# MLP down product: the third item's sum formed as (A11 - A22) - A21, with A21 + A22 made behind it

## What was changed

One VectorE operation is added to each up step of the first seven rounds, in the sixth of its seven turns (`I_B22`): it writes A11 - A22 into the S2 tile. Behind the last square S2 is then completed by one subtraction of A21 and does not wait for S1. VectorE's order becomes S2, S4, S1, S3; behind an odd step it is S2, S4, low part of S2, S1, low part of S1, S3. ScalarE's order behind an odd step (high part of S2, high part of S1, copies) is not changed; the count that it awaits for S1 becomes the third.

```diff
@@ -342,6 +342,7 @@
         res = [sem("res0"), sem("res1")]
         pre_ready, op_raw, op_hi, op_lo = sem("pre_ready"), sem("op_raw"), sem("op_hi"), sem("op_lo")
         up_in, dn_in = [sem(f"up_in{c}") for c in range(4)], [sem(f"dn_in{c}") for c in range(4)]
+        hid_pre = sem("hid_pre")
         t_ready, copied, summed = sem("t_ready"), sem("copied"), sem("summed")
         sq_ready = sem("sq_ready")
         sq_sum, ms_done, root2, inv_ready = sem("sq_sum"), sem("ms_done"), sem("root2"), sem("inv_ready")
@@ -1188,7 +1189,7 @@
             def hidden_sums_hi(p, names):
 
                 for name in names:
-                    act.wait_ge(hid_sum, 4 * p + ("S1", "S2", "S4", "S3").index(name) + 1)
+                    act.wait_ge(hid_sum, 4 * p + ("S2", "S4", "S1", "S3").index(name) + 1)
                     nc.scalar.activation(hid[name, p % RP, 0][:], hid_raw[name, p % RP][:], ACT.Copy).then_inc(hid_hi, 1)
 
             def root2_of():
@@ -1750,17 +1751,23 @@
                 a11, a12, a22, a21 = (sums[b][q][:] for b in range(4))
                 s1, s2, s3, s4 = (hid_raw[name, q][:] for name in ("S1", "S2", "S3", "S4"))
                 for name in names:
-                    if name == "S1":
+                    if name == "S2":
                         dve.wait_ge(squared, 4 * p + 4)
+                        dve.wait_ge(hid_pre, p + 1)
+                        nc.vector.tensor_tensor(s2, s2, a21, ALU.subtract).then_inc(hid_sum, 1)
+                    elif name == "S1":
                         nc.vector.tensor_tensor(s1, a21, a22, ALU.add).then_inc(hid_sum, 1)
-                    elif name == "S2":
-                        dve.wait_ge(hid_sum, 4 * p + 1)
-                        nc.vector.tensor_tensor(s2, a11, s1, ALU.subtract).then_inc(hid_sum, 1)
                     elif name == "S3":
                         nc.vector.tensor_tensor(s3, a11, a21, ALU.subtract).then_inc(hid_sum, 1)
                     else:
-                        dve.wait_ge(hid_sum, 4 * p + 2)
+                        dve.wait_ge(hid_sum, 4 * p + 1)
                         nc.vector.tensor_tensor(s4, a12, s2, ALU.add).then_inc(hid_sum, 1)
+
+            def first_of_s2(p):
+
+                q = p % RP
+                dve.wait_ge(squared, 4 * p + 2)
+                nc.vector.tensor_tensor(hid_raw["S2", q][:], sums[0][q][:], sums[2][q][:], ALU.subtract).then_inc(hid_pre, 1)
 
             def hidden_sums_lo(p, names):
 
@@ -1785,8 +1792,10 @@
                         g = item(r, N_PROD * k + i)
                         tail = i == 0 and 1 <= k <= RP and r < ROUNDS - 1
                         if tail and k == RP:
-                            hidden_sums(p - 1, ("S1", "S2", "S4"))
-                            hidden_sums_lo(p - 1, ("S2", "S1"))
+                            hidden_sums(p - 1, ("S2", "S4"))
+                            hidden_sums_lo(p - 1, ("S2",))
+                            hidden_sums(p - 1, ("S1",))
+                            hidden_sums_lo(p - 1, ("S1",))
                             hidden_sums(p - 1, ("S3",))
                         if tail:
                             item_lo(g - 1 + RING)
@@ -1807,7 +1816,7 @@
                             item_lo(g + RING)
                             combine(g + RING)
                         if tail and k < RP:
-                            hidden_sums(p - 1, ("S1", "S2", "S4", "S3"))
+                            hidden_sums(p - 1, ("S2", "S4", "S1", "S3"))
                             hidden_sums_lo(p - 1, ("S2", "S1"))
                         if tail:
                             hidden_sums_lo(p - 1, ("S3", "S4"))
@@ -1817,6 +1826,8 @@
                             hidden_lo(p, 0)
                         if k < RP and i == I_T3:
                             hidden_lo(p, 1)
+                        if k < RP and i == I_B22 and r < ROUNDS - 1:
+                            first_of_s2(p)
                         if k < RP and i == I_T4 and r == ROUNDS - 1:
                             hidden_lo(p, 3)
 
```

## What the kernel has to compute

```python
D_MODEL = 1024
SEQ = 1024
DEPTH = 1
D_FF = 4 * D_MODEL
...
        h = rmsnorm(x, norm2_g[l])
        x = x + jnp.square(jax.nn.relu(h @ w_ff1[l])) @ w_ff2[l]
    return rmsnorm(x, final_g)
```

## The kernel as it stood

| | |
|---|---|
| time, median of 3 | 1440.65 us (1440.62 to 1442.61) |
| profiled execution: time, span | 1438.79 us, 1437.1 us |
| TensorE matmuls, busy | 1402.7 us, 98% of the span |
| VectorE, busy | 1010.9 us, 70% |
| ScalarE, busy | 716.4 us, 50% |
| TensorE idle before the first matmul (L2285) of a down item on an S tile | 4.4 us in 7 waits, longest 0.9 us, ended by "issue" |
| ScalarE idle before the copy L1175, ended by "issue" | 7.1 us in 7 waits |

### One profiled run, no edit

The page is one execution under the profiler, slowest core; times in us unless marked ns, Lnnn a source line. Parts: engine busy times, 40 slices in busy tenths (PEclk is TensorE's granted clock), DMA queues, the critical chain, the costliest instruction groups (busy, mean ns, idle before and its releaser), DMA issues.

```text
span 1437.1 us, 19034 instructions
## 1 busy us (share of the span) xinstructions
PE 1402.7 (98%) x6653; PEld 1152.7 (80%) x6653; DVE 1010.9 (70%) x2100; ACT 716.4 (50%) x1382; POOL 159.8 (11%) x176
## 2 busy tenths in 40 slices
PE   9999999999999999899999999999999999999997
PEld 7778787788878888678888778787878878787886
DVE  6254447888788888766557986859596867777654
ACT  6111236666665666622224654546464555555464
POOL 2000000010101010000040011120303030212100
PEclk9999999999999999999999999999999999999999
DMA  6364351222221222275232246372919283745553
GB/s 207 105 202 118 108 141 45 60 63 59 63 60 41 63 59 64 81 245 176 92 99 93 61 84 134 85 146 62 173 44 163 58 153 82 132 99 107 117 161 117
DMA packets 159532, 151.73 MB, mean 106 GB/s; under 512 B 12260, under 2 KB 124440, under 8 KB 159441
## 3 DMA queue, kind: packets, MB, share of 16 engines
q1 hardware_dynamic: 143312, 121.20, 28.1%
q0 software_dynamic: 16128, 29.37, 13.9%
HBM read 94.43 MB, written 56.10 MB: 105 GB/s over the span
## 4 chain that ended last, share of the span: by engine, by line
PE 86%; DVE 9%; issue 2%; ACT 1%; DMA 1%; DVEq 0%; POOL 0%; POOLq 0%; ACTq 0%; SPq 0%
PE psU L1876 7%; PE psU L1877 7%; PE psU L1878 7%; PE psX L2094 4%; PE psU L2285 4%; PE psU L2248 4%; PE psU L2249 4%; PE psU L2250 4%; PE psU L2286 4%; PE psU L2287 4%; PE psX L1876 3%; PE psX L1877 3%; PE psX L1878 3%; PE psX L2248 3%; PE psX L2249 3%; PE psX L2250 3%
## 5 line engine op out<-in xcount | busy, mean ns | idle before, releaser
L1602 DVE TENSOR_TENSOR ring_lo<-raw,ring_hi 128x512 fp32r<-128x512 f32 x150 | 103.1, 687 | 73.1 <-ACT ring_hi L1100 73.1
L863 POOL DMA_DIRECT2D residual_scratch<-csum x112 | 98.1, 913 | 492.3 <-DVE csum L1779 426.8
L1876 PE MATMUL psU<-ahi,whi 128*128 128x512 f32 x352 | 138.6, 394 | 0.2 <-DVE alo L1299 0.2
L1878 PE MATMUL psU<-ahi,wlo 128*128 128x512 f32 x352 | 137.1, 389 | 0.0
L1877 PE MATMUL psU<-alo,whi 128*128 128x512 f32 x352 | 137.0, 389 | 0.0
L1004 ACT ACTIVATE pth<-psX 128x512 fp32r<-128x512 f32 x148 | 88.1, 595 | 88.5 <-PE psX L2094 88.3
L996 ACT ACTIVATE prob<-prob,nb 128x64 f32<-128x64 f32 (+8 forms) x192 | 114.8, 600 | 27.5 <-DVE nb L1490 27.4
L1100 ACT ACTIVATE ring_hi<-raw 128x512 fp32r<-128x512 f32 x150 | 92.7, 625 | 63.7 <-PE psU L2287 23.3
L1514 DVE TENSOR_TENSOR ptl<-psX,pth 128x512 fp32r<-128x512 f32 x132 | 90.6, 687 | 30.9 <-ACT pth L1004 29.7
L1876 PE MATMUL psX<-ahi,whi 128*128 128x512 f32 x256 | 109.3, 427 | 1.6 <-ACT zst L1018 1.5
L1877 PE MATMUL psX<-alo,whi 128*128 128x512 f32 x256 | 100.9, 394 | 0.0
(11 more groups left out here) (329 smaller groups left out, 3729.8 us busy)
## 6 DMA issues: line engine op xcount, KB each, us to landing
raw<-in_w_ff_dram SPq DMA_DIRECT2D x120, 256.0 KB, 4.3
residual_scratch<-csum POOLq DMA_DIRECT2D x112, 256.0 KB, 5.8
wraw<-in_w_in_dram SPq DMA_DIRECT2D x31, 512.0 KB, 4.2
gate_scratch<-zst SPq DMA_DIRECT2D x32, 256.0 KB, 3.2
mg<-gate_scratch SPq DMA_DIRECT2D x16, 512.0 KB, 3.6
proj_scratch<-stage SPq DMA_DIRECT2D x15, 512.0 KB, 2.9
xt<-in_x_dram SPq DMA_DIRECT2D x8, 512.0 KB, 7.3
qraw<-proj_scratch SPq DMA_DIRECT2D x32, 128.0 KB, 3.0
```

Source lines behind the costliest of these rows:

```text
L863: pool.dma_start(resid[rows, cols], sums[b][e][:], accum_op=ALU.add).then_inc(added[b][e], 16)
L1602: nc.vector.tensor_tensor(lo, raw_of(g), hi.bitcast(f32), ALU.subtract).then_inc(w_lo, 1)
L1876: nc.tensor.matmul(ps, whi[:, slot, w], hi[:, k, cols], start=start, stop=False)
L1878: return nc.tensor.matmul(ps, wlo[:, slot, w], hi[:, k, cols], start=False, stop=stop)
```

## Forecast, written ahead of the run

TensorE, 98% busy, was taken to set the time, waiting in each of seven rounds for ScalarE's copy. A loss of 1.2 us a round gives 8.4 us; 1440.65 + 8.4 = 1449 us, 8 times in 10 between 1445 and 1451.5.

## Measured

The kernel now needs 0.64% more time.

The changed kernel takes 1449.8 us (median of 9 executions), the kernel before 1440.55 us (median of 10): a ratio of 1.0064, 95% interval 1.0053 to 1.0075, which is 9.2 us more (7.6 to 10.8). The profiled execution of the changed kernel took 1446.99 us, its span is 1445.2 us, against 1437.1 us before. VectorE is busy for 1018.9 us (1010.9 before: 14 operations more), TensorE for 1402.2 us.

The account below looks back on a forecast made before the run.

Parts of the forecast that it names:

- The prediction's rival: Third down item: TensorE awaits S2's low part, seven 0.58 us waits go, 1436.5 us; faster by over 0.2% given 0.04.
- a full start-to-start distance: VectorE, up step: the operation made ahead pushes relu, square and sums back by one pitch, 0.60 us.
- the first copy's 1.3 us: Third down item, first half: ScalarE's copy starts near 919.55 instead of 918.24, so TensorE starts 1.3 us later.
- The sum: Seven rounds' down products: about 1.2 us lost a round, 8.4 us in all, added to 1440.65 us.

## Afterwards

### Why the prediction was right

The main cause, outright: in each of seven rounds TensorE waits for two copies that ScalarE makes of a PSUM bank which the third down item uses again, one copy for each half of the item, and the change makes both copies late. S1, S2, S3 and S4 are sums of blocks that VectorE makes behind an up step; ScalarE makes the high part of each, and VectorE then the low part. The first copy stands in ScalarE's queue behind the high part of S1; the second waits until VectorE has made the last sum, S3. The change makes both late in two ways. An added VectorE operation pushes the whole chain back by one operation. The new order puts S1 behind S2, S4 and the low part of S2, where it was first; then VectorE waits 0.70 us for the high part of S1 before it can make S1's low part, and S3 comes behind that. S2, which the change makes earlier, was not what TensorE waited for. From the start of the first item to the second half of the third it took 7.74 us before and 8.90 us after, 1.16 us more a round, 8.1 us in seven. With the added operation kept, but the first copy taken ahead of S1's high part and S3 made ahead of S1's low part, it took 7.50 us and the kernel 1439.48 us, a ratio of 0.9999 (0.9989 to 1.0008) to the kernel before; with the change the kernel took 1449.8 us, a ratio of 1.0064 (1.0053 to 1.0075). That difference is what the two copies wait for.

Point by point:

- **What ends TensorE's wait.** For the wait ahead of the item's first half the trace of before gave no releaser ("issue"); the prediction took the ScalarE copy that ended 0.10 us ahead of the matmul. In the changed kernel that copy runs from 920.69 to 921.27 and the matmul starts at 921.37, 0.10 us behind it again, while the low part of S2 had been done at 919.51. With only the first copy moved ahead of S1's high part, the wait moves to the item's second half, and there the profile names the second copy as the releaser, 12.1 us in 7 waits. In the kernel before, in the changed one and in both kernels with the first copy moved, the second half starts 0.05 to 0.06 us behind the end of the second copy. The prediction's rival, that TensorE waits for the low part of S2 and the change brings 4 us, falls with this: S2 was indeed done 0.24 us earlier (4.17 us behind the first item's start, for 4.41), and the matmul came 1.24 us later (7.42 us behind that start, for 6.18).
- **The operation made ahead is not free.** The prediction read from VectorE's timeline that the operations around it follow one another directly, so that one more costs a full start-to-start distance, 0.60 us. With that operation alone added to the kernel before, the stretch of the seven rounds' down products took 506.5 us in place of 502.3: 4.2 us, 7 x 0.60. (The whole kernel took 1447.31 us, ratio 1.0043, 1.0029 to 1.0056, more than 4.2 us would give; 4.2 us is the lower end of that interval.) VectorE is busy for only 70% of the span; the share says nothing of the microsecond in which the operation was put. The Trainium skill (Vector Engine (DVE) Microarchitecture Reference, 5.2 Measured stream behaviour on trn2) gives 1.0417 ns per column and about 75 ns per instruction for built-in one- and two-source operations in a row, measured there on streams of 32-bit integers; that is 0.61 us for 512 columns, as an estimate from that page. The trace, in float32, agrees, with starts at 914.84, 915.45 and 916.05.
- **The order is the other half.** With the new order and no operation made ahead (S2 formed without A22) the stretch took 506.2 us, 3.9 us more than before. The two halves add to 8.1 us, the cost of the whole change in that stretch (510.4 us for 502.3).
- **The second copy holds the loss.** The prediction let 1.2 of the first copy's 1.3 us stay, because the second copy waits for S3, the last sum. Measured: the first half of the item starts 1.24 us later, the second 1.16 us. When the first copy alone was taken out from behind S1's high part, nothing came back (1450.45 us, ratio 1.0066, 1.0050 to 1.0082): TensorE began the item on time and then stood still for up to 1.7 us ahead of its second half, since the second copy still waited for S3.
- **The sum.** 7 x 1.2 = 8.4 us was predicted; the traces have 7 x 1.16 = 8.1 us in the seven rounds, the timed executions 9.2 us (7.6 to 10.8). The interval holds both. The prediction left out 0.5 us that the added operation costs once, in the first round's up steps, where TensorE waits 0.43 us for the low part of a weight tile that VectorE now makes later; with it the traces have 8.6 us.

A further wait that the prediction did not name turned up and cost nothing: with the added operation the low part of A12 comes late too, and TensorE's weight loads and matmuls of the second item wait for it. The row of the changed kernel, among what ended the idle time ahead of the down products (us in total, times):

```profile
  DVE hA L1745: 2.9, 8
```

It was 0.2 us, once, before, and also with the new order but no added operation. It lies ahead of the longer wait for the copy, which takes it in: the way from the first item to the second half of the third grew by 1.16 us with it included.

### What to carry to other kernels

An operand that is made earlier gains nothing while the consumer waits for something else in the queue behind it: before reordering a chain, find which instruction of which engine ends the wait, and then list everything that stands ahead of that instruction in its engine's program order. Here a step that was moved back on VectorE delayed what ScalarE had queued behind the step's consumer, unrelated copies, and then VectorE itself, which stood 0.70 us waiting for that consumer with S3 behind it; changing ScalarE's order alone gave nothing back, changing the order on both engines gave back all. To split a change that does two things, measure one at a time over the stretch that it touches, from a first to a last instruction, so that what the rest of the execution did stays out, and see that the stretch holds every place that the edit touches: here 0.5 us lay ahead of it.

### What had not been expected of the hardware

Two executions of kernels that do the same work ahead of the MLP came to it 3.7 us apart: the up products begin at 791.2 us in the kernel before and at 794.9 us in the kernel with only the added operation. Most of that was lost between 105 and 120 us, where none of the code differs. Here are three windows of each, TensorE alone (columns: the window in us, its length, TensorE's busy time and matmuls, the granted clock as a share of full speed, DMA share, GB/s), first of the kernel before:

```profile
105.00:110.00 5.00, 5.00 (x34) 1.00 0.48 138
110.00:115.00 5.00, 5.00 (x30) 1.00 1.04 265
115.00:120.00 5.00, 5.00 (x24) 1.00 0.14 27
```

then of the kernel with the added operation:

```profile
105.00:110.00 5.00, 5.00 (x35) 0.99 0.51 150
110.00:115.00 5.00, 5.00 (x19) 0.50 1.06 259
115.00:120.00 5.00, 5.00 (x20) 0.82 0.06 11
```

From 110 to 115 us the granted clock is 0.50, the 1.2 GHz level, for the second kernel and 1.00, 2.4 GHz, for the first, though TensorE is shown as busy throughout in both and in the five microseconds ahead of it; 39 matmuls were done in ten microseconds in place of 54. What TensorE did just before the clock fell, and while it did, is the same work in both, 32 matmuls of only two columns each, in the kernel before and then in the other:

```profile
107.89 3.63 PE L1980 MATMUL psX<-pe,cw 128*128 128x2 f32 x32
```

```profile
107.62 4.70 PE L1990 MATMUL psX<-pe,cw 128*128 128x2 f32 x32
```

Of the six profiled executions of this case, each with this group, three show the lower clock there (means of 0.50, 0.58 and 0.66 from 110 to 115 us) and three show 1.00. What sets them apart was not tried. That is why spans of kernels like these should not be compared to the microsecond from one profile each.
